# Gate bias as two 256-column matmuls, and identity matmuls ahead of two waits, in the hybrid mixers

## The edit

In each of the two mixers: eight identity matmuls into bank 4 after unit 8, behind a wait for ScalarE's copy of bank 4 (`up_ready`) and ahead of the wait for `RH` (`row_in`); five more ahead of the first level's wait for `LM` (`lm_ready`). In the gate the bias is written by two matmuls of contraction 4, 128 partitions and 256 columns, before the eight products, which accumulate on it; the eight bias matmuls of 64 partitions and 128 columns go.

```diff
                 u(8)
+                pe.wait_ge(s["up_ready"], 3 * l + 3)
+                keep_busy(4, 8)
                 pe.wait_ge(s["row_in"], 5 * l + 4)
                 pairs(BH, RH, 4)
                 pairs(KH, RH, 6)
...
+                        if lv == 1 and t == 0:
+                            keep_busy(4, 5)
                         pe.wait_ge(s["lm_ready"], m + 1)
...
                 pe.wait_ge(s["vn_ready"], l + 1)
+                both = SGB[:, :].rearrange("h (a s) -> h a s", a=1).broadcast_to([4, TT, P])
+                pick = SEL[:, :, :].rearrange("k h p -> k (h p)")
+                for i in R(2):
+                    at_ = 2 * i * P
+                    mm(BANK[6][:, at_:at_ + S].rearrange("p (a s) -> p a s", a=TT), pick[0:4, at_ + 64:at_ + 64 + P], both,
+                       start=(i == 0), stop=False, skip_group_check=True)
                 for t in R(TT):
                     for h in R(4):
                         o, i, _, hc = heads(h)
-                        dst = BANK[6][o:o + 64, (2 * i + t) * P:(2 * i + t + 1) * P]
-                        mm(dst, VR[:, t, hc], WT[:, h, :], start=True, stop=False)
-                        last = mm(dst, SEL[0:4, h, 0:64], SGB[:, :], start=False, stop=True)
+                        last = mm(BANK[6][o:o + 64, (2 * i + t) * P:(2 * i + t + 1) * P], VR[:, t, hc], WT[:, h, :],
+                                  start=False, stop=True, skip_group_check=True)
                 last.then_inc(s["sp_mm"], 1)
```

## The computation

```python
def spatial_gating(u, v, w_s, b_s, ln_w, ln_b):          # the "gate"
    v = layer_norm(v, ln_w, ln_b)
    v = v.reshape(Bsz, S // CHUNK, CHUNK, N_HEADS, G // N_HEADS)   # CHUNK 128, 4 heads of 64
    w = w_s * jnp.tril(jnp.ones((CHUNK, CHUNK), w_s.dtype))
    s = jnp.einsum("hts,bnshd->bnthd", w, v) + b_s.T[None, None, :, :, None]
    return u * s.reshape(Bsz, S, G)

def rwkv7_recurrence(r, w, k, v, a, b):
    def step(state, inp):
        r_t, w_t, k_t, v_t, a_t, b_t = inp
        sa = jnp.einsum("bhij,bhj->bhi", state, a_t)
        state = state * w_t[:, :, None, :] + sa[..., None] * b_t[:, :, None, :] \
              + v_t[..., None] * k_t[:, :, None, :]
        y = jnp.einsum("bhij,bhj->bhi", state, r_t)
        return state, y
    ...
```

## The kernel as it stood

| what | value |
|---|---|
| median of three runs | 2659.42 us (2658.03 to 2663.51) |
| the profiled execution's own time | 2654.37 us |
| its span in the trace | 2652.6 us |
| mean granted clock of TensorE | 0.984 |
| TensorE busy | 2575.5 us, 97% |
| VectorE busy | 1916.3 us, 72% |
| ScalarE busy | 1465.9 us, 55% |
| chain that ended last | TensorE 90%, VectorE 7%, ScalarE 1%, issue 1% |

### One profiled run, no edit

How to read it: one execution, slowest core, us unless ns; L and a number is a source line. 1 busy time by engine, 2 the same in 40 slices (tenths; PEclk the granted TensorE clock), 3 DMA queues, 4 the chain that set the end, 5 groups by cost and what they waited for, 6 DMA issues and landing times.

```text
span 2652.6 us, 41283 instructions
## 1 busy us (share of the span) xinstructions
PE 2575.5 (97%) x15588; PEld 2261.1 (85%) x15588; DVE 1916.3 (72%) x2596; ACT 1465.9 (55%) x1870; POOL 64.5 (2%) x137
## 2 busy tenths in 40 slices
PE   9999999899999999999999999999999999899998
PEld 8699987788888888888888799898899899898997
DVE  5555564789898989989999755687655655787554
ACT  5444453577777777777787644522533533523433
POOL 7000000000000000000000000000000000000000
PEclk9899999999999999999999999989999999989999
DMA  7255544499999999999999855522566466313562
GB/s 206 80 173 181 178 138 134 151 365 362 348 355 367 355 349 354 370 354 356 354 364 364 261 183 184 147 71 78 177 190 187 154 190 188 114 59 101 182 189 96
DMA packets 481895, 597.26 MB, mean 225 GB/s; under 512 B 21882, under 2 KB 313154, under 8 KB 481760
## 3 DMA queue, kind: packets, MB, share of 16 engines
q1 hardware_dynamic: 478048, 589.47, 66.0%
q0 software_dynamic: 3712, 6.00, 0.8%
HBM read 594.35 MB, written 1.05 MB: 224 GB/s over the span
## 4 chain that ended last, share of the span: by engine, by line
PE 90%; DVE 7%; ACT 1%; issue 1%; DMA 0%; SPq 0%; DVEq 0%; ACTq 0%
PE bank L601 24%; PE bank L763 24%; PE bank L789 12%; PE bank L613 11%; PE bank L585 5%; PE bank L582 2%; PE bank L1342 1%; DVE arena L2654 1%; PE bank L904 1%; PE bank L774 1%; PE bank L1073 1%; PE bank L819 1%; DVE wlo_ring L1957 1%; PE bank L825 1%; PE bank L710 1%
## 5 line engine op out<-in xcount | busy, mean ns | idle before, releaser
L1957 DVE TENSOR_TENSOR wlo_ring<-raw_ring,whi_ring 128x1024 fp32r<-128x1024 f32 (+1 forms) x1122 | 1319.6, 1219 | 131.8 <-ACT whi_ring L1394 122.1
L1394 ACT CAST whi_ring<-raw_ring 128x1024 fp32r<-128x1024 f32 (+1 forms) x1122 | 1141.4, 1053 | 205.7 <-DMA raw_ring<-in_od_exp_w_dram 152.1
L601 PE MATMUL bank<-xhi,whi_ring 128*128 128x256 f32 x1760 | 498.8, 283 | 1.0 <-DVE xlo L2014 1.0
L601 PE MATMUL bank<-xhi,wlo_ring 128*128 128x256 f32 x1760 | 498.0, 283 | 0.0
L601 PE MATMUL bank<-xlo,whi_ring 128*128 128x256 f32 x1760 | 497.9, 283 | 0.0
L601 PEld LDWEIGHTS bank<-xhi,whi_ring 128*128 128x128 f32 x1760 | 337.2, 192 | 5.7 <-issue 1.8
L601 PEld LDWEIGHTS bank<-xlo,whi_ring 128*128 128x128 f32 x1760 | 337.4, 192 | 3.9
L601 PEld LDWEIGHTS bank<-xhi,wlo_ring 128*128 128x128 f32 x1760 | 337.3, 192 | 0.0
L2032 DVE TENSOR_TENSOR hid<-sil,bank 128x256 f32<-128x256 f32 x110 | 46.3, 421 | 402.3 <-ACT sil L1445 402.3
L1445 ACT ACTIVATE sil<-bank 128x256 f32<-128x256 f32 x110 | 42.3, 385 | 499.1 <-PE bank L601 499.1
L763 PE MATMUL bank<-whi_ring,xg0hi 128*128 128x512 f32 x448 | 180.3, 402 | 0.7 <-issue 0.7
(11 more groups left out here) (504 smaller groups left out, 3832.3 us busy)
## 6 DMA issues: line engine op xcount, KB each, us to landing
raw_ring<-in_od_exp_w_dram SPq DMA_DIRECT2D x672, 512.0 KB, 5.5
raw_ring<-in_ffn_w_gate_dram SPq DMA_DIRECT2D x88, 512.0 KB, 3.9
raw_ring<-in_ffn_w_up_dram SPq DMA_DIRECT2D x88, 512.0 KB, 5.5
raw_ring<-in_ffn_w_down_dram SPq DMA_DIRECT2D x88, 512.0 KB, 5.4
raw_ring<-in_ev_ffn_w_dram SPq DMA_DIRECT2D x66, 512.0 KB, 5.3
raw_ring<-in_w_in_dram SPq DMA_DIRECT2D x42, 512.0 KB, 3.8
raw_ring<-in_od_w_in_dram SPq DMA_DIRECT2D x24, 512.0 KB, 4.2
raw_ring<-in_ev_w_in_dram SPq DMA_DIRECT2D x20, 512.0 KB, 6.5
```

Of the source, the lines that this page charges most:

```text
L601: last = mm(BANK[qb][:, half * S:half * S + n], w[:, kt, :], x, start=(kt == 0 and a == 0), stop=(kt == KT - 1 and a == 2))
L1394: nc.scalar.copy(WHI[:, slot, 0:n], RAW[:, slot, 0:n]).then_inc(s["hi_ready"], 1)
L1957: V_.tensor_tensor(WLO[:, slot, 0:n], RAW[:, slot, 0:n], WHI[:, slot, 0:n].bitcast(F32), ALU.subtract)\
```

## Timing with the edit

Change in run time: -0.37%.

The changed kernel takes 2647.18 us (median of 20 runs, 2644.47 to 2655.20), the kernel before 2657.77 us in its own 20 runs. The ratio is 0.9963, with a 95% interval of 0.9955 to 0.9971: faster by 0.37%, about 9.8 us (0.0037 x 2657.77), between 7.7 and 12.0 us.

A forecast was written before the change was run, and what follows sets the result against it. TensorE was taken to bound the kernel, taking turns with VectorE in the mixers. Gate 9 us plus bursts 5.5 us gave 14.5 us, a little held back by VectorE: likeliest 2646 us, range 2640 to 2653.

The forecast's parts named there:

- the "little" that it took off for VectorE: After the mixers' changed stages: VectorE would later hold back a little of the summed 14.5 us; no separate size given.
- the gate's stage: Gate in the first mixer: 7.5 us of alternating contractions would become about 2.3 us, some 5 us less.
- The gate's worth: Gate in both mixers: 9 us gained, since nearly all of VectorE's 9.7 us idle time moves what follows.
- the next limit: Behind the gate: VectorE's taps would keep more gain from a clock that stays up from passing on.
- the bursts: Identity products ahead of the pairs and first level: 3.5 us a mixer, 7 us, counted at four fifths: 5.5 us.
- the gap that the first burst leaves: Ahead of the pairs: eight identity products fill about 1.9 of 2.88 idle us, leaving near 1 us.
- something that holds part of the gain back: Between the pairs: VectorE's masks hold back part of the up to 4.7 us from a full clock.
- the second burst: Ahead of the first level: five identity products take about 1.2 us, fitting into 1.38 us of idle time.
- the prediction's own slower case: Clock falls despite bursts, five products take 2.4 us where 1.38 were idle, gate's gain becomes waits: 2662 us; slower 0.02.
- The price of a clock that stays up: Pairs and first level's matmuls: a clock staying at 1.00 gains 3.5 us a mixer, 7 us in all.

## Afterwards

### Why the prediction was right in direction and range, and which terms it mis-sized

The prediction gave 2646 us (2640 to 2653); the kernel takes 2647.18 us. Its sum, 14.5 us (about 13.4 with the "little" that it took off for VectorE), was too large: the timed gain is 9.8 us by the ratio and 10.6 us between the medians, and the pair of traces has 7.98 us in the two mixers. It started from a median of before that was 1.65 us above that of the twenty runs, which hid part of the error.

**The main cause of the gain is the gate's stage**, and it was named rightly. In the traces it is the only stretch that shrank by more than 2 us. The prediction said that 32 instructions alternating between contractions of 128 and 4 take 7.5 us in the first mixer, and that the new stage, sixteen products and four bias instructions in two groups, takes 2.3. It took 2.15 us, and the stretch around the gate went from 13.59 and 12.19 us to 7.01 and 7.01, 11.8 us over both mixers. With the bias left in eight small matmuls but moved ahead of the eight products the stage took 2.11 us and the kernel 2647.69 us, so the order alone does it: 0.18 us an instruction in alternation, 0.07 us in two groups. With the gate changed and no identity matmuls the stretch was 7.01 and 7.00 us too, and the kernel took 2653.17 us beside 2657.27.

The prediction read all of the 7.5 us as the price of alternation, and part of it was the clock. In the second mixer the same 32 instructions ran at 2.4 GHz and took 5.8 us; in the first the clock fell to 1.2 GHz amid them, though TensorE had not waited, and the unit behind the gate ran at 1.2 GHz at least in part in both mixers. By an estimate from these numbers, 7.3 of the 11.8 us are the alternation itself (twice 5.8 less 2.15) and the other 4.5 the clock, which with the old order was lost in or just behind the gate in all four mixers traced (two of the kernel before, two of it with the identity matmuls) and with the new order in none of twelve.

**The gate's worth, predicted at 9 us for both mixers, was 6.0 in the traces.** Of the 11.8 us, 2.5 went into a longer wait for VectorE's last taps, as the prediction expected: it named the taps as the next limit. The failed assumption is that what VectorE gains moves everything behind it. The wait grew from 1.5 to 2.8 us, and behind it TensorE's clock fell to 1.2 GHz in both mixers, where it had held before, which cost another 1.6 us in each (8.55 and 8.57 us from the sum over `Z1` to the products on `G`, before 6.95 and 6.96). With nine identity matmuls in that wait the stretch was 7.01 and 7.00 us, and the kernel took 2641.05 us; only about half of that kernel's further gain in the trace is from this stretch (3.1 of 6.05 us), most of the rest from a clock that happened to hold elsewhere. 11.8 less 2.5 is 9.2 us by unrounded figures, so the term was sized for a clock that stays up. By the timing the gate alone gave 4.1 us between the medians, and its interval (0 to 8.2 us) leaves the predicted 9 out; on top of the identity matmuls it gave 6.95 us between the medians (2654.13 and 2647.18) and 7.02 in the traces.

**The step that failed is in the bursts, the identity matmuls ahead of two waits, priced at 5.5 us: 3.5 us a mixer with four chances in five that the clock stays up.** In the profiled execution it fell in both mixers, by an estimate from the windows about 4 us later than before in the first and 2 us later in the second, and from the first transpose of `XT` through the pairs and the first level the traces have 1.8 us over both. The mechanism failed; how far the size did is open. With the bursts and the old gate the kernel took 2654.13 us beside 2657.27, a ratio of 0.9991 (0.9975 to 1.0008) that holds both nothing and 5.5 us, and without them but with the new gate it took 2653.17 us, 6.0 more than the changed kernel.

The prediction counted the gap that the first burst leaves, "near 1 us" (it was 1.10), and took that for safe; it did not count the 0.82 us that follow between the two sets of pairs, where TensorE waits for VectorE's mask at full clock: those masks it had down only as something that holds part of the gain back. It also counted the second burst at 1.2 us in idle time. At half clock it took 2.50 us and ended after the mask was there: the first level then started 1.58 us after VectorE's mask began, where the kernel before needed 0.74. That is the harmful mechanism of the prediction's own slower case, and it came true at a cost of 0.8 us in the first mixer. Leaving that burst out changed nothing that the timing shows (2648.58 us): the level began 1.00 and 0.64 us sooner, but its matmuls took 0.7 and 0.9 us more, because the clock then returned later.

The price of a clock that stays up was right. With the gaps filled by more identity matmuls, four more ahead of the pairs and three between the two sets, the clock held through the stretch in both mixers, it was 4.08 and 3.26 us shorter than before, 3.7 a mixer against the predicted 3.5, and the kernel took 2641.24 us.

"A little held back by VectorE later" did not happen in the levels: between the first level and the gate all kernels took 55.4 to 55.8 us, so what the bursts gained arrived at the gate whole.

The Trainium skill, "TensorE: Matmul & The Clock Gate", section "HAM oscillation — how this bites in real kernels", describes this loss: waits between bursts of matmuls take the clock down again, and the work behind them starts slow. The trace agrees in kind: each fall in the pairs and behind the taps followed waits of TensorE, 1.10 with 0.82 us in one case and 2.8 us in the other. They are shorter than the 3 to 5 us for DMA in that section's example, and here the measurement decides; the fall in the old gate followed no wait at all. The Trainium skill, "TensorE: Matmul & The Clock Gate", section "What's actually happening", says that the activity monitor runs on its own time, not on the program's. The runs fit that but do not prove it: the same 1.10 and 0.82 us cost the clock in both mixers of the changed kernel, and not in the second mixer when nine identity matmuls had been added elsewhere; a wait of 2.75 us ahead of the sum over `Z1` cost 1.6 us in the first mixer of the kernel with the grouped bias and nothing in the second.

What stays open: why alternating the contraction costs 0.11 us an instruction; how the timed gain divides between the gate and the bursts; how often the clock holds through the pairs in executions that were not profiled, and how much of the difference between 7.98 us in the traces and 9.8 us in the timing comes from that.

### What to carry to other kernels

Where a matmul with a short contraction, such as a bias, stands behind each of several long ones, put all the short ones ahead and let the long ones accumulate on them; their number and width matter far less than the alternation. A gain on one engine turns into a longer wait at the next limit, and on TensorE a longer wait can also lower the clock of what follows, so price a change with the waits it will create. Identity matmuls in a wait pay when they fill it nearly whole and the waits right behind it are filled too; a burst that leaves a gap may find the clock low and then delay the work it was to speed up.

### What the runs showed of the hardware

- Alternating contractions of 128 and 4 costs TensorE 0.18 us an instruction at full clock, on 64 columns of weights and 128 of data; in two groups the same instructions take 0.07 us. At 1.2 GHz the alternation took 0.31 us an instruction, so it grew by less than the clock fell. In the first mixer of the kernel before, the clock fell during this alternation although TensorE was busy all the time (2.00 of 2 us, the granted clock 0.50 from 1820 us on), and in the second just behind it.
- Two waits of 1.10 and 0.82 us with 1.7 us of matmuls between them cost 2.4 GHz in nine of the ten mixers that had them, the changed kernel's two among them, and not in the tenth; with the gaps filled it held in both mixers. A wait of 2.8 us ahead of the sum over `Z1` cost it in eight of ten mixers, one of 1.5 us in none of four.
- Four bias instructions of 256 columns and 128 partitions took 1.12 us, sixteen of 128 columns and 64 partitions 1.09 us: no difference.
